# Roots and reciprocals of the recurrence's two norms with positions on the partitions

## The edit

The square of the keys (`t1`) and of the centred outputs (`y2`) are now the stationary operand, in four pieces of 128 positions, against two columns of `ones_h`: the sums come out as 128 positions x 8 (four pieces x two heads). Floor, root and reciprocal work on these 128x8 elements. `spread_out` copies them over the 64 channels of each head (128x512, back in `t1` or `y2`), and `turn_back` transposes the four 128x128 pieces on TensorE into a `side` bank, from which VectorE multiplies. The reciprocal of the keys stands ahead of the scan and no longer behind it; the reciprocals and the product of the output norm leave `norm_aside` and stand in `norm_vector`; two `next(tail)` move by some weaves.

```diff
--- before.py
+++ after.py
@@ -370,10 +370,10 @@
         raw = carried[:, 0:3 * (S + 1)].rearrange("p (a b) -> p a b", b=S + 1)
         cu, cch, cy = carried[:, 3 * S + 3:4 * S + 5], carried[:, 4 * S + 5:5 * S + 5], carried[:, 5 * S + 5:]
         (strictT, strict, inclT, level_all, level1T, reset, low, diff, rw_pos, rw_inv, rw_prev, kk, kx, vv, rr, t1, t2, cum,
-         blocks, tokens, states, ka_rest, rs_q) = views(
+         blocks, tokens, states, ka_rest, rs_q, k_root, y_root) = views(
             ("strictT", P), ("strict", P), ("inclT", C), ("level", 6, P), ("level1T", P), ("reset", NC, C), ("low", S), ("diff", S),
             ("pos", S), ("inv", S), ("prev", S), ("kk", S), ("kx", S), ("vv", S), ("rr", S), ("t1", S), ("t2", S), ("cum", S),
-            ("blocks", 4 * HC, P), ("tokens", 8 * HC, P), ("states", HC, P), ("ka_rest", 4), ("rs_q", S))
+            ("blocks", 4 * HC, P), ("tokens", 8 * HC, P), ("states", HC, P), ("ka_rest", 4), ("rs_q", S), ("k_root", 8), ("y_root", 8))
         abd, bbd, kbd, vbd = (blocks[:, HC * n:HC * n + HC, :] for n in range(4))
         atok, btok, ktok, vtok, LT, Lm, AK = (tokens[:, HC * n:HC * n + HC, :] for n in range(7))
         RB, RK = (tokens[:, n:n + 2, :].rearrange("p a (b c) -> p (a b) c", c=C) for n in (7 * HC, 7 * HC + 2))
@@ -1113,7 +1113,7 @@
                 T.wait_ge(freed)
                 T.wait_ge(GR.after("constants"))
                 T.wait_ge(SR.after("k_square", l, j))
-                T.mm(b, ones_h, t1, True, True).then_inc(*PR.step("k_norm", l, j))
+                sums_by_position(T, b, t1).then_inc(*PR.step("k_norm", l, j))
                 T.walk.allow(("shifted", l, j))
                 c = slice(P * j, P * j + P)
                 b, freed = side.take(SR, "w", l, j)
@@ -1128,9 +1128,10 @@
                 next(tail, None)
                 weave(T, 2)
                 next(tail, None)
+                turn_back(T, t1, VR.after("k_spread", l, j), "kk", "k_inverse", l, j)
                 weave(T, 6)
+                weave(T, 4)
                 next(tail, None)
-                weave(T, 4)
                 for half in range(2):
                     rwkv_products(T, l, j, half)
                     PR.note("all", "unit", l, j, half)
@@ -1210,15 +1211,39 @@
             if half == 1:
                 T.held_free = SR.after("y", l, j)
 
+        def sums_by_position(T, b, a):
+
+            for i in range(QT):
+                m = T.mm(b[:, 2 * i:2 * i + 2], a[:, P * i:P * i + P], ones_h[:, 0:P:RW_N], True, True)
+            return m
+
+        def turn_back(T, a, ready, reader, name, l, j):
+
+            b, freed = side.take(VR, reader, l, j)
+            T.wait_ge(freed)
+            T.wait_ge(ready)
+            for i in range(QT):
+                t = T.tr(b[:, P * i:P * i + P], a[:, P * i:P * i + P], ident)
+            t.then_inc(*PR.step(name, l, j))
+
+        def spread_out(V, o, a):
+
+            return V.cp(o.rearrange("p (n c) -> p n c", c=RW_N), bc(a, [P, 2 * QT, RW_N], 2))
+
         def norm_tensor(T, l, j):
-            for n, name in enumerate(("centre", "spread")):
-                b, freed = side.take(VR, name, l, j)
-                T.wait_ge(freed)
-                T.wait_ge(SR.after(("y", "y_square")[n], l, j))
-                T.mm(b, ones_h, (yT, y2)[n], True, True).then_inc(*PR.step(name, l, j))
-                yield
+            b, freed = side.take(VR, "centre", l, j)
+            T.wait_ge(freed)
+            T.wait_ge(SR.after("y", l, j))
+            T.mm(b, ones_h, yT, True, True).then_inc(*PR.step("centre", l, j))
+            yield
+            b, freed = side.take(VR, "spread", l, j)
+            T.wait_ge(freed)
+            T.wait_ge(SR.after("y_square", l, j))
+            sums_by_position(T, b, y2).then_inc(*PR.step("spread", l, j))
+            yield
             yield
             until(T, "rwgate", l, j)
+            turn_back(T, y2, VR.after("y_spread", l, j), "y_normed", "y_inverse", l, j)
             yield
 
         def rwkv_vector(V, l):
@@ -1254,19 +1279,21 @@
                 V.walk.allow(("shifted", l, j))
                 weave(V, 3)
                 V.wait_ge(PR.after("k_norm", l, j))
-                V.ts(t1, side.of("norm_floor", l, j), 1e-24, MAX).then_inc(*VR.step("norm_floor", l, j))
+                V.ts(k_root, side.of("norm_floor", l, j)[:, 0:2 * QT], 1e-24, MAX).then_inc(*VR.step("norm_floor", l, j))
                 next(tail, None)
                 weave(V, 2)
+                V.wait_ge(SR.after("k_root", l, j))
+                V.recip(k_root, k_root).then_inc(*VR.step("k_inverse", l, j))
+                V.wait_ge(VR.after("k_inverse", l, j))
+                spread_out(V, t1, k_root).then_inc(*VR.step("k_spread", l, j))
                 V.wait_ge(SR.after("w", l, j))
                 V.wait_ge(GR.after("masks", l))
                 V.scan(cum, reset.rearrange("p a b -> p (a b)"), t2, MUL, ADD).then_inc(*VR.step("cum", l, j))
                 V.wait_ge(VR.last())
                 V.tt(rw_prev, cum, t2, SUB).then_inc(*VR.step("cum_before", l, j))
                 weave(V, 2)
-                V.wait_ge(SR.after("k_root", l, j))
-                V.recip(t1, t1).then_inc(*VR.step())
-                V.wait_ge(VR.last())
-                V.tt(kk, kk, t1, MUL).then_inc(*VR.step("kk", l, j))
+                V.wait_ge(PR.after("k_inverse", l, j))
+                V.tt(kk, kk, side.of("kk", l, j), MUL).then_inc(*VR.step("kk", l, j))
                 weave(V, 2)
                 V.wait_ge(SR.after("a", l, j))
                 V.wait_ge(VR.after("kk", l, j))
@@ -1279,9 +1306,8 @@
                 blocks_vector(V, l, j, 0)
                 weave(V, 1)
                 next(tail, None)
-                weave(V, 1)
+                weave(V, 3)
                 next(tail, None)
-                weave(V, 2)
                 for half in range(2):
                     rwkv_takes_vector(V, l, j, half)
                     VR.note("all", "unit", l, j, half)
@@ -1361,23 +1387,22 @@
             V.stt(yT, side.of("centre", l, j), -1.0 / RW_N, yT, MUL, ADD).then_inc(*VR.step("centre", l, j))
             yield
             V.wait_ge(PR.after("spread", l, j))
-            V.ts(y2, side.of("spread", l, j), 1.0 / RW_N, MUL, GN_EPS, ADD).then_inc(*VR.step("spread", l, j))
+            V.ts(y_root, side.of("spread", l, j)[:, 0:2 * QT], 1.0 / RW_N, MUL, GN_EPS, ADD).then_inc(*VR.step("spread", l, j))
             yield
+            V.wait_ge(SR.after("y_root", l, j))
+            V.recip(y_root, y_root).then_inc(*VR.step("y_inverse", l, j))
+            V.wait_ge(VR.after("y_inverse", l, j))
+            spread_out(V, y2, y_root).then_inc(*VR.step("y_spread", l, j))
+            yield
+            until(V, "rwgate", l, j)
+            V.wait_ge(PR.after("y_inverse", l, j))
+            V.wait_ge(VR.after("centre", l, j))
+            V.tt(yT, yT, side.of("y_normed", l, j), MUL).then_inc(*VR.step("y_normed", l, j))
             V.aside = chain(V.aside, norm_aside(V, l, j))
             yield
-            until(V, "rwgate", l, j)
-            yield
 
         def norm_aside(V, l, j):
 
-            V.wait_ge(SR.after("y_root", l, j))
-            for n in range(QT):
-                c = slice(P * n, P * n + P)
-                V.recip(y2[:, c], y2[:, c]).then_inc(*VR.step("y_inverse", l, j))
-                yield
-            V.wait_ge(VR.after("y_inverse", l, j))
-            V.tt(yT, yT, y2, MUL).then_inc(*VR.step("y_normed", l, j))
-            yield
             V.wait_ge(VR.after("y_normed", l, j))
             V.ts(yT, yT, col("gng", l, j), MUL, col("gnb", l, j), ADD).then_inc(*VR.step("y_gained", l, j))
             yield
@@ -1415,7 +1440,7 @@
                 E.act(diff, side.of("a", l, j), ACT.Sigmoid, bias=col("a0", l, j)).then_inc(*SR.step("a", l, j))
                 weave(E, 3)
                 E.wait_ge(VR.after("norm_floor", l, j))
-                E.act(t1, t1, ACT.Sqrt).then_inc(*SR.step("k_root", l, j))
+                E.act(k_root, k_root, ACT.Sqrt).then_inc(*SR.step("k_root", l, j))
                 next(tail, None)
                 weave(E, 2)
                 E.wait_ge(VR.after("cum", l, j))
@@ -1489,7 +1514,7 @@
             E.act(y2, yT, ACT.Square).then_inc(*SR.step("y_square", l, j))
             yield
             E.wait_ge(VR.after("spread", l, j))
-            E.act(y2, y2, ACT.Sqrt).then_inc(*SR.step("y_root", l, j))
+            E.act(y_root, y_root, ACT.Sqrt).then_inc(*SR.step("y_root", l, j))
             yield
             yield
             until(E, "rwgate", l, j)
```

## The computation

```python
kk = (k * k_k).reshape(B, S, RWKV_HEADS, RWKV_N).astype(jnp.float32)
kk = (kk / jnp.maximum(jnp.linalg.norm(kk, axis=-1, keepdims=True), 1e-12)).astype(k.dtype)
...
y = _rwkv7_scan(r, decay, k, v, -kk, kk * a)
yf = y.astype(jnp.float32)
ym = jnp.mean(yf, -1, keepdims=True)
yv = jnp.mean(jnp.square(yf - ym), -1, keepdims=True)
y = ((yf - ym) * lax.rsqrt(yv + RWKV_GN_EPS)).astype(v.dtype)
y = y * gn_g.reshape(RWKV_HEADS, RWKV_N) + gn_b.reshape(RWKV_HEADS, RWKV_N)
```

## The kernel as it stood

| what | value |
|---|---|
| time, median of 3 | 3943.51 us (3941.85 to 3943.56) |
| profiled execution, its own time | 3936.32 us |
| profiled execution, span | 3934.7 us |
| PE busy | 3770.2 us (96%), x18372 |
| PEld (weight loads, beside PE) | 2989.7 us (76%) |
| DVE busy | 1938.1 us (49%), x3381 |
| ACT busy | 1377.6 us (35%), x2516 |
| POOL busy | 352.2 us (9%), x363 |
| chain that ended last | PE 86%, DVE 8%, ACT 3%, DMA 1%, issue 1%, POOL 1% |
| mean granted TensorE clock | 0.986 of full |

### Its profile

One profiled execution on the slowest core, in us unless ns is written; L12 is line 12 of the kernel. 1 busy time (PEld: TensorE's weight loads), 2 busy tenths in 40 slices (PEclk: granted clock), 3 DMA queues, 4 the chain that ended last, 5 costly groups with the idle time before them and its releaser, 6 DMA issues.

```text
span 3934.7 us, 45007 instructions
## 1 busy us (share of the span) xinstructions
PE 3770.2 (96%) x18372; PEld 2989.7 (76%) x18372; DVE 1938.1 (49%) x3381; ACT 1377.6 (35%) x2516; POOL 352.2 (9%) x363
## 2 busy tenths in 40 slices
PE   8999999999998999998999998999999999999999
PEld 6878777666786878777766686877878777787887
DVE  5453554333546453554333577456944445444432
ACT  4232332334325232332333333333233444443322
POOL 2211111000121211112000230000000000000000
PEclk9999999999899999999999899999999999999999
DMA  4111111111222111111111123533333433234443
GB/s 146 54 54 54 54 43 65 65 54 54 67 95 78 54 54 54 54 54 54 65 65 51 57 96 108 143 107 115 121 102 96 147 105 103 90 118 143 143 134 115
DMA packets 89742, 337.49 MB, mean 86 GB/s; under 512 B 25664, under 2 KB 26048, under 8 KB 57920
## 3 DMA queue, kind: packets, MB, share of 16 engines
q1 hardware_dynamic: 89536, 334.61, 25.6%
HBM read 303.12 MB, written 31.46 MB: 85 GB/s over the span
## 4 chain that ended last, share of the span: by engine, by line
PE 86%; DVE 8%; ACT 3%; DMA 1%; issue 1%; POOL 1%; SPq 0%; ACTq 0%; DVEq 0%; POOLq 0%
PE bank L151 85%; DVE weights_lo L159 2%; PE bank L154 1%; DVE mix L159 1%; ACT weights_hi L192 1%; DVE t L176 1%; DVE c_powers L159 1%; POOL mix L159 1%; DVE blocks L167 0%; DMA ld_bc<-in_bc 0%; ACT t L192 0%; DVE xlo L159 0%; ACT L192 0%; DVE mix L176 0%; DVE blocks L159 0%
## 5 line engine op out<-in xcount | busy, mean ns | idle before, releaser
L151 PE MATMUL bank<-xhi,weights_hi 128*128 128x512 f32 x3072 | 1281.7, 417 | 56.9 <-DVE weights_lo L159 32.5
L159 DVE TENSOR_TENSOR weights_lo<-weights,weights_hi 128x512 fp32r<-128x512 f32 x976 | 692.4, 713 | 1146.8 <-ACT weights_hi L192 1143.2
L151 PE MATMUL bank<-xhi,weights_lo 128*128 128x512 f32 x3072 | 1207.2, 393 | 0.0
L151 PE MATMUL bank<-xlo,weights_hi 128*128 128x512 f32 x3072 | 1203.1, 392 | 0.0
L192 ACT ACTIVATE weights_hi<-weights 128x512 fp32r<-128x512 f32 x976 | 610.4, 629 | 1065.3 <-PE bank L151 1061.4
L151 PEld LDWEIGHTS bank<-xhi,weights_hi 128*128 128x128 f32 x3072 | 582.5, 190 | 196.1 <-issue 49.7
L151 PEld LDWEIGHTS bank<-xhi,weights_lo 128*128 128x128 f32 x3072 | 579.1, 189 | 128.4
L151 PEld LDWEIGHTS bank<-xlo,weights_hi 128*128 128x128 f32 x3072 | 582.2, 190 | 102.9 <-issue 7.2
L151 PEld LDWEIGHTS bank<-mix 128*128 128x128 f32 x1792 | 235.0, 193 | 52.5 <-ACT mix L192 13.8
L151 PE MATMUL bank<-mix 128*128 128x128 f32 x1792 | 239.6, 277 | 26.4 <-POOL mix L159 13.5
L159 DVE TENSOR_TENSOR mix<-mix,bank 128x512 f32<-128x512 f32 x232 | 157.9, 682 | 111.9 <-PE bank L151 108.4
(11 more groups left out here) (388 smaller groups left out, 4196.1 us busy)
## 6 DMA issues: line engine op xcount, KB each, us to landing
weights<-in_wide SPq DMA_DIRECT2D x244, 1024.0 KB, 4.8
blocks<-in_narrow SPq DMA_DIRECT2D x20, 512.0 KB, 4.4
spill<-cos SPq DMA_DIRECT2D x36, 256.0 KB, 2.0
spill<-sin SPq DMA_DIRECT2D x36, 256.0 KB, 2.0
head<-spill SPq DMA_DIRECT2D x32, 256.0 KB, 3.7
gate<-spill SPq DMA_DIRECT2D x32, 256.0 KB, 2.7
x_scratch<-mix SPq DMA_DIRECT2D x16, 256.0 KB, 5.7
ld_bc<-in_bc SPq DMA_DIRECT2D x16, 256.0 KB, 3.1
```

The lines of the kernel that those rows point to most:

```text
L151: return Nothing() if self.e is None else self.e.matmul(o, lhsT, rhs, start=start, stop=stop)
L159: return Nothing() if self.e is None else self.e.tensor_tensor(o, a, b, op)
```

## A guess before measuring

TensorE, busy 3770 of 3935 us, was taken to bound the kernel. -37 + 20 + 7.7 gave about -9 us; with some old waits staying, it predicted 3937 us, range 3924 to 3952 us.

## Timing with the edit

About level: a run takes 0.36% less time than it did.

The changed kernel takes 3926.63 us (median of 5, 3919.04 to 3928.65) where the kernel before takes 3941.85 us (median of 5 on the same chip): a ratio of 0.9964, with a 95% interval of 0.9947 to 0.998. The profiled execution's span falls from 3934.7 to 3924.9 us. VectorE's busy time falls from 1938.1 to 1886.6 us, TensorE's rises from 3770.2 to 3775.4 us.

The account below looks back on a forecast made before the run.

Parts of the forecast that it names:

- old waits: TensorE's unit-start waits for low halves, products and blocks: most of 18.6 us per layer should vanish, up to 37 us.
- new wait: TensorE waits for the spread root: 2 to 4 us in the unit shown, 2.5 us taken for each, 20 us total.
- transposes: Sixteen new sets of four transposes on TensorE, at 0.12 us each, add 7.7 us.
- The step that credited both norms: In each unit about 7 us of VectorE's long reciprocals go; two 0.6 us broadcast copies come: about 6 us less.
- sums by position: On TensorE, eight records of 0.12 us, 0.96 us, replace sums of 1.02 us: no change.

## Review

### Why the prediction was right, and which terms were off

The forecast's sum was a gain of 9 us, from 37 us of old waits taken away against 20 us of a new wait and 7.7 us of transposes; with some old waits allowed to stay it named 3937 us. The changed kernel took 3926.63 us, 15.2 us less than before between the medians (ratio 0.9964, 0.9947 to 0.998). That lies inside the range of 3924 to 3952 us, near its fast edge, and 10 us below the time named.

**The main cause** is the 3.34 us reciprocal of the keys' norm, which held VectorE, an engine busy for only half of the span, at the start of each unit. What VectorE did behind it (low halves of weights, blocks for the next products, the read of a PSUM bank) came late to TensorE. With only the reciprocals' length put back as idle work, in the new order, the kernel took 3944.93 us, 18.3 us more than the changed kernel's 3926.63 us; with only the keys' norm changed it took 3927.03 us, the same as with both; with only the output's norm changed it took 3940.43 us, no different from before.

**The step on the old waits was right.** Up to 37 us were to vanish; 32.2 us did (low halves 36.0 to 21.3 us, products 13.2 to 0.9 us, blocks 5.2 to 0 us).

**The step that credited both norms was wrong in half.** It counted about 7 us of long reciprocals in each unit, half of them the output norm's four pieces of 0.94 us. The change of that norm is worth nothing that can be measured: made alone, it gave a ratio of 0.9999 (0.9989 to 1.0008). The wait at the first products went from 13.2 to 1.9 us, and 15.7 us appeared ahead of the output norm's new transposes. With the keys' norm alone changed, and the four pieces still in place, the wait at the products fell to 2.8 us. That wait was a sign of VectorE's lateness, not of the work that stood just ahead of it.

**The new wait was named and nearly sized.** 20 us were forecast, 15.8 us measured, 13.2 of them for the keys' spread; in the unit that the forecast worked out, 2 to 4 us were expected and 3.27 us came. With the keys' transposes asked for 12 matmuls later, 12.1 us of that wait went and 5.8 us came up ahead of the output norm's transposes; the kernel took 3913.97 us, 12.7 us below the changed kernel, of which 5.8 us is waiting. So the wait is in part a cost and in part a change of place.

**The transposes were sized right.** 7.7 us were forecast; by the starts of the sets and of the matmuls behind them they take some 7.5 us by estimate (0.38 to 0.50 us for a set of four, 0.74 us at the lower clock). The sums by position cost what they replace, as forecast.

**The clock was left out of the sum.** In two units (one in each layer) the new wait of 3.27 us is followed by a stretch at the lower of TensorE's two clock levels, 1.2 GHz. In the first layer's unit 5.94 us pass from the start of the transposes to the thirteenth matmul behind them, where 3.20 us pass in the kernel with the later transposes, whose clock stayed up: 2.7 us. Other stretches at the lower clock differ between the traces too, and how much of those follows from the change was not isolated.

**That the sum came near was partly luck.** With the terms as measured the sum is still 9 us (32.2 less 15.8 less 7.5), because two errors of 4 to 5 us cancel; but 15 us were gained. At the same mean granted clock, which itself depends in part on the waits, the gain is 15.3 us at 0.987 (3919.04 us after, 3934.3 us before, mean of two) and 14.6 us at 0.983 (3928.65 us after, 3943.3 us before, mean of seven). The two traces show only 9.8 us, with the kernel before traced at 0.986 and the changed kernel at 0.984. In the first layer of these traces the stage behind the recurrence starts at 772.1 us after 779.7 us, a gain of 7.6 us for four of the eight units. Where the 6 us lie that the sum lacks, no run here shows.

### What to carry to other kernels

A half-idle engine that works in program order can still hold the bottleneck: look for its longest single instruction, and for what stands behind it in its queue, before its busy share. A wait belongs to the lateness that builds up ahead of it, so removing the instruction just in front may only move it; put one part back at a time to see which one pays. When work is handed through the bottleneck engine and back, place its share where the input is already there: twelve matmuls of distance took 12.1 us off one wait here, though 5.8 us of it came up again at the next such place. And look at the mean granted clock before two single traces are compared: executions of the unchanged kernel alone spread from 3932.82 us (mean clock 0.987) to 3944.39 us (0.983).

### What the runs showed of the hardware

A wait can cost TensorE more than its length. In the changed kernel's second unit the granted clock fell from 1.00 to 0.50 in a wait of 3.27 us, and stayed there from about 241 to 247.5 us; with the same transposes asked for later the wait was 0.55 us and the clock stayed at 1.00. In the kernel with only the output norm changed, 3.03 us of waiting up to 261 us were followed by four microseconds at 0.50. Waits of 1.78, 1.65 and 2.22 us in the kernel before left the clock at 1.00. The length alone does not decide: with only the keys' norm changed, a wait of 2.19 us up to 1589.5 us was followed by a stretch at 0.50, and one of 2.19 us up to 402 us was not. The Trainium skill, "TensorE: Matmul & The Clock Gate", section "Part 1: The HAM clock gate (the "warmup" mystery)", says that the array runs at 1.2 GHz once it has been idle and at 2.4 GHz when busy; the traces agree in the two levels, 0.50 and 1.00.

Four fp32 transposes of 128x128 in a row show 0.60 to 0.66 us of busy time and sixteen 1.9 us, but to the start of the next matmul 0.38 to 0.50 and 1.74 us pass: a small set costs about its share of a large one. A broadcast copy of 128x512 from eight values in each partition took 0.43 us, less than the 0.6 us assumed.
